# Modulation weight pieces of a two-layer hybrid diffusion step: all of pairs 1 and 2 inside the attention units

**Profiler page.** One profiled execution on the slowest core, in us unless ns is written; L12 is line 12 of the kernel. 1 busy time (PEld: TensorE's weight loads), 2 busy tenths in 40 slices (PEclk: granted clock), 3 DMA queues, 4 the chain that ended last, 5 costly groups with the idle time before them and its releaser, 6 DMA issues.

```text
span 1531.6 us, 17793 instructions
## 1 busy us (share of the span) xinstructions
PE 1346.5 (88%) x6666; PEld 1068.0 (70%) x6668; DVE 1022.0 (67%) x1142; ACT 732.8 (48%) x680; POOL 28.9 (2%) x44
## 2 busy tenths in 40 slices
PE   3789999996889999999849999999587999999992
PEld 0668788865578787777637777787467787878772
DVE  0545666655558878788685465665556787878885
ACT  0433464512156667576522355354215576766760
POOL 3000000000000000000010000000000000000000
PEclk9989999987879999999969999999785999999997
DMA  9645453336559989899465465344431898989970
GB/s 334 230 159 194 177 198 128 110 138 251 210 199 309 350 286 342 287 341 342 168 198 171 170 224 193 117 137 166 172 134 56 279 339 294 338 293 341 340 275 29
DMA packets 95540, 345.31 MB, mean 225 GB/s; under 512 B 8436, under 2 KB 11856, under 8 KB 79568
## 3 DMA queue, kind: packets, MB, share of 16 engines
q1 hardware_dynamic: 92400, 332.87, 61.3%
q0 software_dynamic: 3040, 11.15, 2.5%
HBM read 341.35 MB, written 3.67 MB: 225 GB/s over the span
## 4 chain that ended last, share of the span: by engine, by line
PE 67%; DVE 16%; DMA 7%; ACT 5%; issue 3%; DVEq 2%; ACTq 0%; SPq 0%
PE bank L745 63%; DVE wl L1493 6%; PE bank L748 3%; DMA raw<-in_w_ada 2%; DMA raw<-in_w_in 2%; ACT wh L1255 2%; DMA raw<-in_moe_w 1%; ACT wh L1438 1%; DVE x L1493 1%; DMA raw<-in_w_o 1%; DVE merged L1493 1%; DVE tmp L1493 1%; DVE x L1613 1%; DVE ygl L1493 0%; DVE stats L1515 0%
## 5 line engine op out<-in xcount | busy, mean ns | idle before, releaser
L1493 DVE TENSOR_TENSOR wl<-raw,wh 128x2048 fp32r<-128x2048 f32 (+1 forms) x268 | 610.5, 2278 | 191.4 <-ACT wh L1255 126.8
L1438 ACT ACTIVATE wh<-raw 128x2048 fp32r<-128x2048 f32 x192 | 367.5, 1916 | 63.3 <-PE bank L745 49.6
L745 PE MATMUL bank<-wh,hTh 128*128 128x512 f32 (+2 forms) x512 | 206.2, 405 | 20.8 <-DVE wl L1493 11.9
L1255 ACT ACTIVATE wh<-raw 128x2048 fp32r<-128x2048 f32 (+2 forms) x78 | 142.6, 1834 | 168.3 <-PE bank L745 77.5
L745 PE MATMUL bank<-wh,xgh 128*128 128x512 f32 x512 | 215.0, 420 | 0.0
L745 PE MATMUL bank<-wl,xgh 128*128 128x512 f32 x512 | 206.9, 404 | 0.0
L745 PE MATMUL bank<-wh,xgl 128*128 128x512 f32 x512 | 206.5, 403 | 0.0
L745 PE MATMUL bank<-wh,hTl 128*128 128x512 f32 (+2 forms) x512 | 201.3, 395 | 0.0
L745 PE MATMUL bank<-wl,hTh 128*128 128x512 f32 (+1 forms) x480 | 192.8, 402 | 0.0
L745 PEld LDWEIGHTS bank<-wh,hTh 128*128 128x128 f32 x512 | 103.2, 202 | 44.1 <-issue 18.8
L745 PEld LDWEIGHTS bank<-wh,hTl 128*128 128x128 f32 x512 | 102.3, 200 | 22.2
(11 more groups left out here) (254 smaller groups left out, 1635.1 us busy)
## 6 DMA issues: line engine op xcount, KB each, us to landing
raw<-in_moe_w SPq DMA_DIRECT2D x256, 512.0 KB, 4.8
raw<-in_moe_w SPq DMA_DIRECT2D x64, 1024.0 KB, 5.6
raw<-in_w_in SPq DMA_DIRECT2D x52, 1024.0 KB, 5.3
raw<-in_w_ada SPq DMA_DIRECT2D x48, 1024.0 KB, 7.1
raw<-in_w_branch SPq DMA_DIRECT2D x12, 1024.0 KB, 5.4
raw<-in_w_o SPq DMA_DIRECT2D x8, 1024.0 KB, 8.3
lnrow<-in_ln_rows POOLq DMA_DIRECT2D x4, 1024.0 KB, 7.6
raw<-in_w_in SPq DMA_DIRECT2D x4, 544.0 KB, 5.4
```

Of the source, the lines that this page charges most:

```text
L745: return behind(nc.tensor.matmul(*args, **kw))
L1255: A_(wh[c][:, 0:n], raw[:, r, 0:n], ACT.Copy).then_inc(part_high[c], 1)
L1438: tally(A_(wh[c][:, :], raw[:, r, :], ACT.Copy), part_high[c])
L1493: return V.tensor_tensor(o, a, b, op)
```

**Timings so far.**

| | before |
|---|---|
| time, median of 3 runs | 1527.36 us |
| profiled execution, its own time | 1533.44 us |
| its span | 1531.6 us |
| mean granted TensorE clock | 0.918 |
| PE busy | 1346.5 us (88%) |
| DVE busy | 1022.0 us (67%) |
| ACT busy | 732.8 us (48%) |
| DMA, mean over the span | 225 GB/s |
| chain that ended last, by engine | PE 67%, DVE 16%, DMA 7%, ACT 5%, issue 3% |

**Computes.**

```python
mod = jax.nn.silu(c) @ w_ada[l] + b_ada[l]          # 1024 x 6144, also for c_ctx
sh1, sc1, g1, sh2, sc2, g2 = jnp.split(mod, 6, axis=-1)
out = token_mixer(x * (1 + sc1) + sh1, ...)          # attention, SSD scan, gMLP; gates; w_o
x = layer_norm(ALPHA * x + g1 * out, ...)
ff = hier_moe(x * (1 + sc2) + sh2, ...)
x = layer_norm(ALPHA * x + g2 * ff, ...)
```

**Patch.** Pair 2's eight ada pieces move from the branch stage into attention units 2 and 3, and pair 1's eight go into units 0 and 1, so each unit has four: one behind its first projection piece, two behind the second, one behind the third. `turn_mod` of pair 1 moves into unit 2, that of pair 2 to the end of the units. Every ada piece except the last of a pair now releases its slot with its own last matmul, and no longer with the next instruction.

```diff
     for i in range(4):
-        out += [FILL[3 * i]] + ada(l, 1, 2 * i, 2 * i + 1) + [FILL[3 * i + 1]] + ada(l, 1, 2 * i + 1, 2 * i + 2) + [FILL[3 * i + 2]]
+        a = ada(l, 1 + i // 2, 4 * (i % 2), 4 * (i % 2) + 4)
+        out += [FILL[3 * i]] + a[:1] + [FILL[3 * i + 1]] + a[1:3] + [FILL[3 * i + 2]] + a[3:]
     out += GATES[0][2:] + BRANCH[0] + GATES[2] + GATES[1]
-    out += BRANCH[2] + ada(l, 2, 0, 3) + BRANCH[1] + ada(l, 2, 3, 8)
+    out += BRANCH[2] + BRANCH[1]
     out += [("wo", c) for c in range(4)] + [("router",)]
...
                 if c == DC - 1:
                     fills(ins, name)
-                release_raw(l, key)
+                    release_raw(l, key)
+                else:
+                    ins.then_inc(slot_free[PIECES[l].index(key) % SLOTS], 1)
...
                     fill(FILL[3 * i])
-                    accumulate(l, "ada1", ("ada", l, 1, 2 * i))
+                    pair, c = 1 + i // 2, 4 * (i % 2)
+                    accumulate(l, f"ada{pair}", ("ada", l, pair, c))
+                    if i == 2:
+                        turn_mod(l, 1)
                     pe.wait_ge(qkT_dve, l * 10 + QKT[i])
...
                     fill(FILL[3 * i + 1])
-                    accumulate(l, "ada1", ("ada", l, 1, 2 * i + 1))
+                    for n in range(1, 3):
+                        accumulate(l, f"ada{pair}", ("ada", l, pair, c + n))
                     pe.wait_ge(prob, l * 4 + i + 1)
...
                     fill(FILL[3 * i + 2])
+                    accumulate(l, f"ada{pair}", ("ada", l, pair, c + 3))
                     pe.wait_ge(pT_ready, l * 4 + i + 1)
...
                 fill(("gate", 0, 1, 0))
-                turn_mod(l, 1)
+                turn_mod(l, 2)
...
                 branch_rows(l, 2, u)
-                for c in range(3):
-                    accumulate(l, "ada2", ("ada", l, 2, c))
                 branch(l, 2)
-                for c in range(3, 6):
-                    accumulate(l, "ada2", ("ada", l, 2, c))
                 branch_rows(l, 1, z)
                 branch(l, 1)
-                for c in range(6, DC):
-                    accumulate(l, "ada2", ("ada", l, 2, c))
...
                     release(("wo", i))
-                    if i == 0:
-                        turn_mod(l, 2)
```

More of the change, by code:

```diff
@@ L189, in make_plan @@
     accumulate("ada1")
+    accumulate("ada2")
     for s in range(2):
@@ L194, in make_plan @@
                 odd(f"cT{g}")
+            if s and g == 0:
+                odd("adaT1")
             odd(f"sw{s}{g}")
@@ L201, in make_plan @@
             odd(f"o{s}{g}")
-    odd("adaT1")
+    odd("adaT2")
     sides(4, 5, 6, 7)
@@ L219, in make_plan @@
     turned(2)
-    accumulate("ada2")
     branch(2)
@@ L230, in make_plan @@
             odd(f"g1_{s}{h}")
-    odd("adaT2")
     for s in range(2):
@@ L1351, in _ @@
                 for i, (s, g) in enumerate(UNITS):
+                    if i == 2:
+                        take_row(l, 1, "ada1")
                     ahead(FILL[3 * i])
@@ L1366, in _ @@
                 ahead(("gate", 0, 1, 0))
-                take_row(l, 1, "ada1")
+                take_row(l, 2, "ada2")
                 branch_turned(0)
@@ L1407, in _ @@
                 ahead(("branch", 1, 1))
-                take_row(l, 2, "ada2")
                 for s in range(2):
@@ L1749, in _ @@
                     ahead(FILL[3 * i])
+                    if i == 2:
+                        modulation(l, 1)
                     w = P
@@ L1790, in _ @@
                 ahead(("gate", 0, 1, 0))
-                modulation(l, 1)
+                modulation(l, 2)
                 branch_turned(0)
@@ L1910, in _ @@
                 ahead(("wo", 3))
-                modulation(l, 2)
                 residual("wo", 0)
```

**Estimate beforehand.** Loading was taken to bound the branch stage's end, with TensorE nearly always busy in the units. Added pieces 8 plus stalls 17 less 15 saved gave +10 us a layer, 20 us in all: 1547 us, range 1524 to 1563.

**Effect.** Run time went up by 2.6%.

| | before | after |
|---|---|---|
| time, median of the runs | 1528.07 us (4 runs) | 1570.55 us (4 runs, 1565.69 to 1574.97) |
| ratio | | 1.0261, 95% interval 1.0225 to 1.0298 |
| profiled execution's span | 1531.6 us | 1573.1 us |
| mean granted TensorE clock | 0.918 | 0.907 |
| PE busy | 1346.5 us | 1359.7 us |

The change costs 42.5 us. The direction was as forecast, but the loss was more than twice the forecast one: 1547 us was predicted (20 us more) and the range ended at 1563 us.

A forecast was written before the change was run, and what follows sets the result against it.

The forecast's parts named there:

- the stall in attention unit 0: Unit 0 of each layer: TensorE would stall 4 us because the third projection piece loads and is split late.
- a fall of TensorE's clock: Attention units: the prediction gave no term or size for a slower TensorE clock.
- The branch stage: End of branch stage: w_o loaded long before saves about 11 us, six ada pieces gone 4 us; 15 us a layer.
- The added pieces: Attention units: TensorE is nearly always busy, so eight more ada pieces cost 1.06 us each, 8 us a layer.
- The stall by the late piece: Units: third projection piece's late load and splits delay the softmax; about 6 us in units 2 and 3, 17 a layer.
- The stages behind the units: After the units: the prediction counted a saving only in the branch stage, none in gates and scan or w_o stage.

**Why the prediction was right in direction and wrong in size.**

The forecast was +20 us in all (10 us in each layer) and the kernel lost 42.5 us. Two steps of the forecast failed: the stall in attention unit 0 was put at 4 us, where TensorE's idle time rose by 11.6 us, and a fall of TensorE's clock had no term, where its matmuls in the units took 12.6 us longer in layer 0.

The main cause, shown both ways: the new load order puts each attention unit's third projection piece into the slot of the unit's own first modulation piece, so that its load starts only when TensorE is in the middle of the unit. With that order alone changed back to one in which the slot comes free a unit earlier, and all else of the change kept, the kernel took 1510.8 us, 0.9865 (0.982 to 0.991) of the kernel before, instead of 1570.6 us ("with the slot repaired" below). With only that lateness put into the kernel before, it took 1590.6 us, 1.0403 of it. That there are more pieces in the units is not what made the kernel slower: the first of these two kernels has all of them there and is faster than the kernel before.

Point by point, in layer 0:

- The branch stage was forecast to give 15 us: 11 us as the first `w_o` load no longer holds up VectorE's merge, 4 us as modulation matmuls go. It went from 52.8 to 37.8 us, TensorE's wait for the merged rows from 11.28 to 2.18 us. From the last matmul of the branches to the merged rows it was 14.3 us (two modulation pieces and waits) and is 2.2 us: 12 us, and 3 us ahead of that. Right within about 1 us each way.
- The added pieces were forecast at 8 us of TensorE in the units. With the slot repaired the units' busy time is 9.9 us above the kernel before, of which 2.1 us is one more turning of a pair, which moved in from behind them. The size of the pieces was right and the turning was left out. (The granted clock of the two kernels differs a little unit by unit, so the 9.9 us are not matmuls alone.)
- The stall by the late piece was forecast as load (5.5 us), two splits, softmax and exponent: 6 us in units 2 and 3, 4 in unit 0, 1 in unit 1. The chain in unit 3 came as written, with a wait of 6.17 us; from the end of the first modulation piece to that of the exponent it was 15.7 us, where the forecast had 16.4 us, 0.5 us of that by a slip (185.6 + 5.5 + 1.9 + 2.3 is 195.3, not 195.9). In unit 2 the wait for the exponent was only 1.38 us, with 2.82 us more for the turned probabilities. All idle time rose by 11.6, 1.8, 3.6 and 4.2 us in units 0 to 3, 21.2 us against the 17 forecast: unit 0 alone was 7.6 us too small in the forecast, and units 2 and 3 were by chance 4.2 us too large.
- The term that failed in this stall was unit 0. I took "VectorE makes this split before the unit's softmax" for all units. In unit 0 the split also stands ahead of the copies of q and k, without which TensorE can't start its scores, and nothing was left to overlap: a wait of 11.6 us (2.5 before the change). With the copies put first the kernel took 1547.9 us, 1.012 (1.0093 to 1.0147) of the kernel before: this one place gives back 23 us. With every late split behind the softmax too, it took 1543.7 us, only 4 us less, as ScalarE's copies of the turned probabilities then stood behind the late splits (8.5 us of waits in layer 0). The function before the loop over units called `ahead` (which splits pieces up to two beyond the one named) once more, and I did not read it as part of unit 0.
- The clock had no term in the forecast, and so was put at nothing without a reason. I counted TensorE's matmuls in the units at the speed of the kernel before. In the changed kernel the granted clock in the four units was 0.80, 0.85, 0.78 and 0.87, against 0.82, 1.00, 0.94 and 1.00 before, and 0.93, 0.95, 0.88 and 1.00 with the slot repaired. Between the two of these kernels that have the same matmuls (changed, and slot repaired) it is 12.6 us of busy time (123.1 against 110.5 us), beside 23.4 us of idle time.
- The stages behind the units had no term but for the branch stage. They gave back 8.1 us: 2.8 us in gates and scan and 5.3 us in the `w_o` stage, where one turning of 2.1 us left and the clock rose from 0.84 to 0.96.

The sum is 21.2 + 9.9 + 12.6 - 15.0 - 8.1 = +20.6 us in layer 0, where 10 us were forecast: 4 us too little idle time, 2 us too little work, 12.6 us of clock, less 8.1 us given back.

The Trainium skill describes the clock's part on the page "TensorE: Matmul & The Clock Gate", section "HAM oscillation — how this bites in real kernels": waits for loads between groups of matmuls let the clock fall, so that the next group starts slow. The trace agrees: the same matmul took 0.63 us just behind the 11.59 us wait and 0.39 us before it and three microseconds later.

VectorE's part is that it takes its work strictly in order: its copies of q and k ran at 113.98 and 114.80 us, right behind the late split, though their inputs had been turned by 93.6 us. The Trainium skill says the same of ScalarE and VectorE on the page "PSUM — Partial Sum Buffer", section "Engine vs sequencer instructions": their queues are first in, first out. The trace agrees, and so does the kernel with the copies ahead of the split.

Not every fall of the clock follows a wait. These are TensorE's rows behind the turning of pair 1 in unit 2 of layer 0, first of the changed kernel and then of the one with the slot repaired:

```profile
179.89 2.09 PE L747 MATMUL bank<-cst,ada_row 128*64 128x4 f32 x32
181.91 1.97 PE L747 MATMUL bank<-kT,qT 64*128 64x128 f32 x8
```

```profile
161.92 2.09 PE L747 MATMUL bank<-cst,ada_row 128*64 128x4 f32 x32
163.94 1.16 PE L747 MATMUL bank<-kT,qT 64*128 64x128 f32 x8
```

In the changed kernel TensorE had no idle time there, and yet the granted clock was 0.51 from 181.9 to 188.7 us; in layer 1 the same turning was followed by 1.16 us, at full speed. With the slot repaired, unit 2's 0.88 comes from one stretch, 147.1 to 156.5 us at 0.50 (1.00 from 157 us to the unit's end), and it begins ahead of any wait: TensorE had been busy without a gap for all of unit 1, last with 24 matmuls of 16 columns and a modulation piece. So a part of the 12.6 us is not the price of waits that just ended.

What stays open: why the clock fell at these places in one execution or layer and not in another, how much of the 12.6 us each fall costs, and why 24.5 us of added idle time cost only 5.0 us of busy time where the lateness was put into the kernel before, against 12.6 us in the changed kernel. No run separates these.

**What to carry to other kernels.**

In a ring of slots that several engines free, where a piece is used matters less than which piece it follows in its slot: for each piece, name the piece that stands as many places earlier as there are slots, who frees its slot and when, and compare that with load plus conversion. Loading order and order of use can differ; here one list edit that let the projection piece overtake two modulation pieces turned a loss of 2.6% into a gain of 1.35% (interval 0.9% to 1.8%). For an engine that works in order, list all that stands behind a wait for a load, also the calls ahead of a loop, and price a new wait of TensorE with the clock that it may cost.

**What the runs showed of the hardware that was not expected.**

The slower matmuls that came with added waits cost half as much as the waits in one pair of kernels (12.6 us beside 23.4 us of idle time, the same matmuls) and a fifth in another (5.0 beside 24.5 us), so no fixed rate can be taken. The clock also fell to its lower level in stretches in which TensorE was busy without a gap (0.51 from 181.9 to 188.7 us of the changed kernel). And the denser loads cost no idle time: with seven megabytes in a unit, DMA shares of 0.61 to 0.71 and up to 272 GB/s, TensorE had less idle time in the units (5.0 us) than the kernel before (7.2 us) had with five.
